# Filler matmuls moved from a recurrence into an inversion, and two areas joined to the panel buffers earlier

## The chip, the cores and the metric

One Trainium2 chip, all 8 cores, each core running the same program on its own tokens and half of the output. The metric is device time in microseconds (us) of the slowest core, as the median of several executions. The profile is one execution, seen on its slowest core (core 3).

## The reference

One layer of a hybrid encoder over 256 tokens of width 2048, in float32: an input projection feeds a sliding-window attention and an RWKV-7 time mix, whose outputs are gated, added and projected; then a cross attention to 256 memory tokens, then a SwiGLU. Cut to what matters:

```python
h = x
hn = rms_norm(h, norm_mix)
q, k, v, p_rwkv, gates = split(hn @ w_in)
o_att  = window_sink_attention(rope(q), rope(k), v) @ w_att_o
o_rwkv = rwkv7_time_mix(p_rwkv, ...) @ w_rwkv_o          # a recurrence over tokens, 16 heads of 64
g_att, g_rwkv = split(sigmoid(gates))
h = h + (g_att * o_att + g_rwkv * o_rwkv) @ w_mix_out
h = h + memory_cross_attention(rms_norm(h), rms_norm(mem), w_xq, w_xkv, w_xo)
h = h + swiglu(rms_norm(h), w_ffn_in, w_ffn_out)

def wkv7_scan(r, w, k, v, a, b):                        # inside rwkv7_time_mix, one step per token
    sa = einsum('bhij,bhj->bhi', state, a_t)
    state = state * w_t + sa[..., None] * b_t + v_t[..., None] * k_t
    y = einsum('bhij,bhj->bhi', state, r_t)
```

## The kernel before

**Weights as panels.** All weights are cut into 232 panels of 128 x 2048 floats (1024 KB), in the order in which TensorE uses them (`ORDER`): the input projections, then from panel 31 on xg, r, g2 (41), gates (42 to 73), att_o (74 to 81), rwkv_o (82 to 89), mix and xk (90 to 109), xv, xq, xo (to 121), ffn (122 to 209) and out (210 to 231). SyncE issues them in that order, one DMA each (line 383 for most). A panel needs a place: `RING` = 8 places in the tile `ring`, and `LATE` areas, which are parts of other tiles that are no longer needed. `JOINS` says which panel is the first one in each area; every other panel takes the place whose last panel is the oldest (`SLOT`, `BEFORE`). Ahead of each DMA SyncE waits until the panel that lay there has been used (`panel_used`), or, for the first one in an area, until the step that last read the area is done. SyncE doesn't pass a panel over: what stands behind a wait waits too.

**The chunked recurrence.** The 256 tokens are four chunks of 64. Inside each chunk a triangular matrix is inverted for 16 heads, doubling the block size in five levels. A level has eight steps on TensorE in the order x0, x1, z0, x2, z1, x3, z2, z3 (32 small matmuls each, line 522); ScalarE copies each x out of PSUM (line 950) and VectorE merges each z into MTT (line 1473). x reads the tiles MT (first half of MTT) and T (A1, part of the tile vecs), z reads TT (second half of MTT). Behind level 1 stand nrb, nrk and bonus. Then the recurrence over chunks: w_c (makT, which is A2 in vecs, with the values, and from chunk 1 on the state; lines 821 and 822), which VectorE copies (line 1559); u_c (TT with the copy of w, line 522), which ScalarE copies (line 950); s_c (lines 834 and 835), from which VectorE makes the state (line 1569, or 1566 and 1567). Each of these needs the one before. In place of the last s stands y (lines 841 to 843), whose first reader is VectorE's line 1574; then a layer norm, yT (line 849) and the products with w_rwkv_o.

**Fills.** So that TensorE has something to do while copies run, it takes independent work in between: a list of generators (`fillers`) with the projections xg, r, g2, gates and att_o, 112 pairs of matmul steps in all. `FILLS` says how many pairs stand ahead of each step, and `FILLED` adds them up. In gates and att_o a pair is four matmuls of 128 x 512 (line 493), and two pairs use one panel. One chunk of 512 output columns (eight pairs in gates, four in att_o) is followed by a turn (line 476), which transposes it. Pairs 33 to 96 are gates, 97 to 112 att_o. Before the change 37 pairs are done ahead of the inversion, 84 when it ends and 106 when y starts. What is left behind yT runs there at once.

**The plan for the areas.** `used_before(step)` estimates from `FILLED` up to which panel TensorE is before a step; `JOINS` adds the number of places to it:

```python
def used_before(step):
    n = FILLED[step]
    return AT_PANEL["xg"][0] + (n // 2 if n <= 4 else 2 + (n - 4) // 3 if n < 28 else 10 + n // 32 + max(n - 32, 0) // 2)
```

Before, `JOINS` is 58, 59, 60 (A3, kT, vT, behind level 1), 81, 82 (first half of MTT, A1, behind the inversion), 122 (the gates, behind mix), 131 (second half of MTT, which until then holds the keys of the cross attention), 132, 133 (hn) and 138 (A2).

GpSimd issues two loads of its own from another queue: x_own (512 KB) behind the inversion (line 422) and the memory tokens (2048 KB) behind y (line 426).

Of the kernel before, what the change touches and what calls it, by code (L numbers as in the profile page):

```python
# [39 lines left out]
NCH = S // CH  # L40
# [10 lines left out]
XH, XD, XL = 4, 128, 256  # L51
# [5 lines left out]
LEVELS = 6  # L57
# [4 lines left out]
PW = TILES * P  # L62
RING = 8
# [9 lines left out]
AT_PANEL = {n: [i for i, m in enumerate(ORDER) if m == n] for n in dict.fromkeys(ORDER)}  # L73
# [22 lines left out]
def narrow_uses(name):  # L96

    uses = []
    for c in range(NARROW[name][0]):
        uses.append(f"{name}_raw{c}")  # L100
        if c % 2 or c == NARROW[name][0] - 1:
# [6 lines left out]
FILLS = {n: 2 for n in ["ma0", "ma1", "ma2", "ma3", "mak0", "mak1", "mak2", "mak3", "fb0", "fb1", "fb2", "sc0", "sc1", "fk0",  # L108
                        "fk1", "fk2"]}
# [3 lines left out]
FILLS |= {"x0_2": 3, "x0_3": 3, "x0_5": 3}  # L113
for _c in range(NCH):
    FILLS |= {f"w{_c}": 2, f"u{_c}": 2, (f"s{_c}" if _c < NCH - 1 else "y"): 2}
FILLS |= {"w0": 0, "mak3": 1, "yT": 3}


# [40 lines left out]
# [4 lines that stand above are left out]
# [1 line left out]


JOINS = [used_before("bonus") + RING + n for n in (1, 2, 3)] + [used_before("w0") + RING + n for n in (4, 5)]
JOINS += [AT_PANEL["mix"][-1] + 14, AT_PANEL["xv"][2] + 15, AT_PANEL["xv"][3] + 15, AT_PANEL["xv"][3] + 16,
          AT_PANEL["xo"][-1] + 17]
LATE = len(JOINS)
SLOT, BEFORE = [], []  # L170
_held = {}
# [27 lines left out]
class Taken:  # L199


    n = 0
# [35 lines left out]
def block_kernel(nc, a, out):  # L238
    ctx = ExitStack()
    with ctx:  # L240
        def sb(name, *shape, dt=F):
            return ctx.enter_context(nc.sbuf_tensor(name, [P, *shape], dt))

        def sem(name):
            return ctx.enter_context(nc.semaphore(name))

        s = {n: sem(n) for n in SEMS}
# [17 lines left out]
        A1, A2, A3, A4, tmp = (vecs[:, n, :, :] for n in range(5))  # L265
        pinc, pend, ybon = sb("pinc", PAIRS, CH), sb("pend", PAIRS, NCH), sb("ybon", PAIRS, CH)
        with ExitStack() as early:
# [7 lines left out]
        gT, yq, qT, rT = sb("gT", PAIRS, CH), sb("yq", PAIRS, HD), sb("qT", PAIRS, CH), sb("rT", PAIRS, CH + 1)  # L275
# [11 lines left out]
        flat = lambda ap: ap.rearrange("p a b -> p (a b)")  # L287
        cut = lambda ap, n0, n, k: ap[:, n0:n0 + n].rearrange("p (k t) -> p k t", k=k)
# [4 lines left out]
        MTf, Xf = flat(MTT[:, :, :]), X[:, :, :, :].rearrange("p a b c -> p (a b c)")  # L293
        k_squares, A2f = A4, flat(A2)
# [5 lines left out]
        gf = flat(gates[:, :, :])  # L300
        aqk, arot, probsT = gf[:, 0:768], gf[:, 768:1536], cut(gf, 1024, 1024, 8)
        scores_sb = cut(Xf, 0, 8 * P, 8)
        kTf, vTf, rTf = (flat(t[:, :, :]) for t in (kT, vT, rT))
        kx, kx_r = cut(MTf, 2 * XH * XL, XH * XL, XH), MTf[:, 3 * XH * XL:4 * XH * XL]
        h = cut(Xf, 0, KD * CH, KD)
        xq, xq_r = cut(rTf, 0, XH * CH, XH), rTf[:, XH * CH:2 * XH * CH]
        xp, xpT, ox = cut(A2f, 0, 512, 2), cut(A2f, 512, 512, 4), cut(A2f, 1024, 256, XH)
        h_sq, hn2 = cut(late34, 0, 1024, KD), cut(late34, 1024, 1024, KD)
        sil = late34[:, 2048:2560].rearrange("p (b n) -> p b n", b=2)
        h_own, res = late34[:, 2560:3072], late34[:, 3072:3584]  # L310
# [1 line left out]
        chf, hnf = flat(chain[:, :, :]), flat(hn[:, :, :])  # L312
        hid, mem_sums = cut(chf, 0, KF * CH, KF), cut(chf, KF * CH, 4 * XL, 4)
        vx = cut(chf, 0, 2 * XH * XD, 2)
        v_tmp = cut(chf, 8 * PAIRS * CH, 2 * S, 2)

        step_done = lambda step: (s["work_done"], WORK[step] + 1)
        used = lambda name: (s["panel_used"], AT_PANEL[name][-1] + 1)
        late = [(flat(A3), step_done("nrb")), (kTf[:, 0:PW], step_done("nrk")),
                (vTf[:, 0:PW], (work_free[WORK["bonus"] % 4], WORK["bonus"] // 4 + 1)),  # L320
                (MTf[:, 0:PW], step_done(f"x3_{LEVELS - 1}")), (flat(A1), step_done(f"x3_{LEVELS - 1}")), (gf, used("mix")),
                (MTf[:, PW:2 * PW], step_done("xs")), (hnf[:, 0:PW], used("xv")), (hnf[:, PW:2 * PW], used("xv")),
                (A2f[:, 0:PW], used("xo"))]
        slot = lambda i: ring[:, SLOT[i], :] if SLOT[i] < RING else late[SLOT[i] - RING][0]
        four_wide = lambda i: slot(i).rearrange("p (n k f) -> p k n f", n=4, k=KW)
        two_wide = lambda i: slot(i).rearrange("p (n k f) -> p k n f", n=2, k=GW)
# [1457 lines left out]
```

How the kernel before makes its waits and increments, by code:

```python
    def link(self, ins):  # L222
        ins.then_inc(self.sem, 1)
        self.n += 1
        self.eng.wait_ge(self.sem, self.n)
# [124 lines left out]
        @block.sync  # L350
        def _(sp):
            for j, (k0, k1) in enumerate(X_PIECES):
                sp.dma_start(hn[:, k0:k1, :], a["x"][:, k0:k1, :]).then_inc(x_in[j], 16)
                if j == 0:
                    sp.dma_start(slot(0), a["panels"][0]).then_inc(panel_full[0], 16)
            for i in range(1, PANELS):
                if i == SPLIT[0] + 1:
                    sp.dma_start(cst[:, :], a["constants"]).then_inc(s["const_in"], 16)
                if BEFORE[i] is not None:
                    sp.wait_ge(s["panel_used"], BEFORE[i] + 1)
                elif i in JOINS:
                    done_with, count = late[SLOT[i] - RING][1]
                    sp.wait_ge(done_with, count)
# [15 lines left out]
                elif i == PANELS - 1:  # L379
                    sp.dma_start(slot(i)[:, 0:PW // 2], src[:, 0:PW // 2]).then_inc(s["last_half"], 16)
                    sp.dma_start(slot(i)[:, PW // 2:PW], src[:, PW // 2:PW]).then_inc(panel_full[SLOT[i]], 16)
                else:
                    sp.dma_start(slot(i), src).then_inc(panel_full[SLOT[i]], 16)
            sp.wait_ge(s["final"], 1)
            sp.dma_start(out, res).then_inc(s["stored"], 16)
            sp.wait_ge(s["stored"], 16)
# [1 line left out]
        @block.gpsimd  # L388
# [26 lines left out]
                small_load(m - KD // 2 - 2)  # L415
            pool.wait_ge(s["const_in"], 16)
            pool.wait_ge(s["panel_used"], SPLIT[-1] + 1)
```

## Time and profile before

| | us |
|---|---|
| median of 3 runs | 832.5 (830.54 to 832.61) |
| the profiled execution | 831.47 |
| its span on the slowest core, core 3 | 829.4 (all cores: 824.0 to 829.4) |
| TensorE busy (matmuls) | 718.5, 87% of the span |
| VectorE, ScalarE, GpSimd busy | 237.4, 177.3, 48.3 |
| moved by DMA | 250.02 MB, mean 301 GB/s |
| chain that ended last | TensorE 58%, DMA 34%, VectorE 5% |

Span is from the first to the last instruction of a core; 2.1 us of the execution lie around it. Matmuls are pipelined and the profiler models their ends, so the time from one start to the next is the safer measure. In rows of instructions PE is TensorE, DVE VectorE, ACT ScalarE, POOL GpSimd and SP SyncE; SPq is SyncE's queue of issues; out<-in names the tiles.

### The profile page before, as it was taken

The page shows a single profiled execution, that of the slowest core. Times are in us where ns is not written, and L with a number is a line of the kernel's source. Part 1 is how long each engine was busy: PE and PEld are TensorE (multiplying, and loading weights), DVE is VectorE, ACT ScalarE, POOL GpSimd, SP SyncE. Part 2 cuts the span into 40 slices and gives each one's busy share as a digit, 9 for nine tenths or more (in the row PEclk, how much of TensorE's full clock was granted, in tenths as well). Part 3 has the DMA queues.
Part 4 walks back from the last instruction along what each step waited for, and adds up shares of the span by engine and source line. Part 5 has one row for each costly group of instructions (what it writes and reads, how often), then busy time and mean ns, then how long its engine had stood idle before and what let it go on. Part 6 is the DMA issues. An engine that isn't in the chain of part 4 may idle for free.

```text
span 829.4 us, 14354 instructions; the slowest of 8 cores (824.0 to 829.4 us)
## 1 busy us (share of the span) xinstructions
PE 718.5 (87%) x6394; PEld 403.5 (49%) x6394; DVE 237.4 (29%) x360; ACT 177.3 (21%) x294; POOL 48.3 (6%) x46
## 2 busy tenths in 40 slices
PE   4999999999999999998999999998666666667665
PEld 3877879455655555664465786442212212212111
DVE  3739956864413231113710252200000000000000
ACT  4474844032322111120300212210000000000000
POOL 0445322000000000000000000000000000000000
PEclk9999999999999999999999999999999999998999
DMA  9975556997598998999999999999999999999995
GB/s 281 337 238 186 164 158 226 297 333 259 169 292 293 324 308 292 305 331 288 330 347 344 338 331 340 343 343 326 340 346 337 334 337 345 341 328 344 344 343 195
DMA packets 44397, 250.02 MB, mean 301 GB/s; under 512 B 3952, under 2 KB 4080, under 8 KB 17840
## 3 DMA queue, kind: packets, MB, share of 16 engines
q1 hardware_dynamic: 43744, 246.14, 88.8%
q0 software_dynamic: 448, 2.88, 1.4%
q8 instruction: 51, 0.84, 0.4%
q10 hardware_dynamic: 144, 0.08, 0.1%
q14 instruction: 10, 0.08, 0.0%
HBM read 248.83 MB, written 0.26 MB: 300 GB/s over the span
## 4 chain that ended last, share of the span: by engine, by line
PE 58%; DMA 34%; DVE 5%; ACT 1%; issue 1%; SPq 0%; ACTq 0%; DVEq 0%
PE st L493 21%; DMA ring<-in_panels 12%; PE mb L522 7%; PE st L465 6%; DMA MTT<-in_panels 4%; DMA hn<-in_panels 4%; DMA ring<-in_out_panels 4%; DMA kT<-in_panels 4%; DMA gates<-in_out_panels 4%; PE st L896 4%; PE st L551 3%; PE st L553 2%; PE st L552 2%; PE st L649 2%; PE st L476 2%; DMA hn<-in_x 2%
## 5 line engine op out<-in xcount | busy, mean ns | idle before, releaser
L493 PE MATMUL st<-ring,vecs 128*64 128x512 f32 x360 | 86.5, 611 | 25.3 <-DMA ring<-in_panels 24.8
L1666 DVE TENSOR_TENSOR chain<-st,vecs 128x256 f32<-128x256 f32 x11 | 4.7, 424 | 228.6 <-ACT vecs L1281 228.6
L493 PE MATMUL st<-ring,hn 128*64 128x512 f32 x272 | 67.7, 607 | 0.0
L493 PEld LDWEIGHTS st<-ring,vecs 128*64 128x64 f32 x360 | 25.2, 139 | 76.8 <-issue 46.0
L971 ACT ACTIVATE by_tokens<-st,rs 128x512 f32<-128x512 f32 x23 | 15.8, 687 | 196.1 <-PE st L493 196.1
L971 ACT ACTIVATE by_tokens<-st 128x512 f32<-128x512 f32 (+1 forms) x34 | 19.8, 583 | 177.1 <-PE st L493 174.2
L465 PE MATMUL st<-hn,ring 128*128 128x256 f32 (+1 forms) x256 | 45.7, 339 | 10.7 <-DMA ring<-in_panels 9.3
L551 PE MATMUL st<-whi,xhi 128*128 128x512 f32 x128 | 51.3, 401 | 2.3 <-DVE wlo L1335 1.7
L553 PE MATMUL st<-wlo,xhi 128*128 128x512 f32 x128 | 50.0, 391 | 0.0
L552 PE MATMUL st<-whi,xlo 128*128 128x512 f32 x128 | 49.9, 390 | 0.0
L1010 ACT ACTIVATE whi<-ring 128x512 fp32r<-128x512 f32 x64 | 40.1, 631 | 43.1 <-PE st L553 41.6
L476 PEld LDWEIGHTS st<-cst,by_tokens 128*64 128x64 f32 x816 | 34.2, 141 | 29.2 <-issue 25.7
L465 PEld LDWEIGHTS st<-hn,ring 128*128 128x128 f32 x256 | 39.8, 197 | 17.0 <-DMA ring<-in_panels 9.3
L1335 DVE TENSOR_TENSOR wlo<-ring,whi 128x512 fp32r<-128x512 f32 x48 | 34.8, 740 | 15.7 <-ACT whi L1010 14.6
L493 PE MATMUL st<-vecs 128*64 128x512 f32 x120 | 28.9, 600 | 11.8 <-DMA vecs<-in_panels 11.8
L1473 DVE COPY_PREDICATED MTT<-lvl,mb 128x512 f32<-128x512 int32 x24 | 17.5, 729 | 70.6 <-PE mb L522 70.6
L476 PE MATMUL st<-cst,by_tokens 128*64 128x64 f32 x816 | 34.2, 226 | 1.5 <-ACT by_tokens L971 1.5
L409 POOL TENSOR_TENSOR wlo<-ring,whi 128x512 fp32r<-128x512 f32 x16 | 25.9, 1620 | 81.1 <-ACT whi L1010 81.1
L551 PEld LDWEIGHTS st<-whi,xhi 128*128 128x128 f32 x128 | 24.0, 188 | 9.3 <-DVE wlo L1335 3.4
L493 PE MATMUL st<-hn,vecs 128*64 128x512 f32 x80 | 19.8, 618 | 9.0 <-DMA hn<-in_panels 9.0
L522 PEld LDWEIGHTS mb<-vecs,MTT 64*64 64x64 f32 x640 | 20.2, 134 | 14.7 <-issue 14.6
L522 PEld LDWEIGHTS mb<-MTT,X 64*64 64x64 f32 x640 | 20.2, 134 | 14.0 <-issue 13.8
(342 smaller groups left out, 974.8 us busy)
## 6 DMA issues: line engine op xcount, KB each, us to landing
ring<-in_panels SPq DMA_DIRECT2D x138, 1024.0 KB, 15.3
vecs<-in_panels SPq DMA_DIRECT2D x23, 1024.0 KB, 20.9
MTT<-in_panels SPq DMA_DIRECT2D x14, 1024.0 KB, 31.8
kT<-in_panels SPq DMA_DIRECT2D x10, 1024.0 KB, 20.4
vT<-in_panels SPq DMA_DIRECT2D x10, 1024.0 KB, 18.8
hn<-in_panels SPq DMA_DIRECT2D x10, 1024.0 KB, 33.4
ring<-in_out_panels SPq DMA_DIRECT2D x8, 1024.0 KB, 33.5
gates<-in_panels SPq DMA_DIRECT2D x5, 1024.0 KB, 32.9
```

The costliest lines, as they stand in the source:

```text
L409: pool.tensor_tensor(as_tiles(wlo[:, t, :]), slot_wide(m)[:, t, :, :], as_tiles(whi[:, t, :].bitcast(F)), SUB)\
L465: last = mm(dst(i), w[:, (i * kd + k) * P:(i * kd + k + 1) * P], moving(k), start=k == 0, stop=k == kd - 1)
L476: last = mm(b[halves[i % 2], at * CH:(at + 1) * CH], by_tokens[:, n % 2, i * CH:(i + 1) * CH], stack, start=True, stop=True)
L493: last = mm(b[halves[k % 2], :], tokens(k), w[:, k % KW * NC:(k % KW + 1) * NC], start=k < 2, stop=k >= kd - 2)
L522: last = mm(dst[q, :], left[q, :], right[q, :], **(flags or dict(start=True, stop=True)))
L551: mm(b[n][:, :], x_hi, whi[:, t, :], start=k == 0, stop=False)
L552: mm(b[n][:, :], x_lo, whi[:, t, :], start=False, stop=False)
L553: last = mm(b[n][:, :], x_hi, wlo[:, t, :], start=False, stop=k == KD - 1)
L896: last = mm(b[:, j * P:(j + 1) * P], memn[:, k, t * P:(t + 1) * P], w[:, k * P:(k + 1) * P], start=k == 0, stop=k == KD - 1)
L971: go(by_tokens[:, n % 2, 0:w], bank(f"{name}_raw{c}")[:, 0:w], ACT.Copy, scale=1.0 if scale is None else scale)\
L1010: go(as_tiles(whi[:, t, :]), slot_wide(m)[:, t, :, :], ACT.Copy).then_inc(s["w_hi"], 1)
L1335: v_.tensor_tensor(as_tiles(wlo[:, t, :]), slot_wide(m)[:, t, :, :], as_tiles(whi[:, t, :].bitcast(F)), SUB)\
```

## The change

It does four things. The fills ahead of w, u, s and y go from two pairs to none. The fills ahead of each z product of the inversion go from one pair to two. Two areas join the panel places within the recurrence: A2 when w3 is done, and the second half of MTT when u3 is done (before, they joined behind xo and xs). So that they are free then, what lay there later is put elsewhere: the keys of the cross attention (kx, kx_r) into the tile chain, its probabilities and outputs (xp, xpT, ox) into gT, yq and qT. 104 pairs are now done when the inversion ends, and none is added until y is done; then yT's three, and five behind it. `used_before` gives 80 for w0, u3 and y, and `JOINS` becomes 60, 61, 62, 92, 93 (the same five areas as before), 94 (A2), 95 (second half of MTT), 124 (gates), 134 and 135 (hn).

```diff
 for _c in range(NCH):
     FILLS |= {f"w{_c}": 2, f"u{_c}": 2, (f"s{_c}" if _c < NCH - 1 else "y"): 2}
+for _l in range(1, LEVELS):
+    FILLS |= {f"{n}_{_l}": 2 for n in ("z0", "z1", "z2", "z3")}
+for _c in range(NCH):
+    FILLS |= {f"w{_c}": 0, f"u{_c}": 0, (f"s{_c}" if _c < NCH - 1 else "y"): 0}
 FILLS |= {"w0": 0, "mak3": 1, "yT": 3}
...
 JOINS = [used_before("bonus") + RING + n for n in (1, 2, 3)] + [used_before("w0") + RING + n for n in (4, 5)]
-JOINS += [AT_PANEL["mix"][-1] + 14, AT_PANEL["xv"][2] + 15, AT_PANEL["xv"][3] + 15, AT_PANEL["xv"][3] + 16,
-          AT_PANEL["xo"][-1] + 17]
+JOINS += [used_before("u3") + RING + 6, used_before("y") + RING + 7]
+JOINS += [AT_PANEL["mix"][-1] + 16, AT_PANEL["xv"][3] + 17, AT_PANEL["xv"][3] + 18]
...
-        kx, kx_r = cut(MTf, 2 * XH * XL, XH * XL, XH), MTf[:, 3 * XH * XL:4 * XH * XL]
...
-        xp, xpT, ox = cut(A2f, 0, 512, 2), cut(A2f, 512, 512, 4), cut(A2f, 1024, 256, XH)
+        xp, xpT, ox = cut(flat(gT[:, :, :]), 0, 512, 2), cut(flat(yq[:, :, :]), 0, 512, 4), cut(flat(qT[:, :, :]), 0, 256, XH)
...
+        kx, kx_r = cut(chf, 2 * XH * XL, XH * XL, XH), chf[:, 3 * XH * XL:4 * XH * XL]
...
-                (MTf[:, 0:PW], step_done(f"x3_{LEVELS - 1}")), (flat(A1), step_done(f"x3_{LEVELS - 1}")), (gf, used("mix")),
-                (MTf[:, PW:2 * PW], step_done("xs")), (hnf[:, 0:PW], used("xv")), (hnf[:, PW:2 * PW], used("xv")),
-                (A2f[:, 0:PW], used("xo"))]
+                (MTf[:, 0:PW], step_done(f"x3_{LEVELS - 1}")), (flat(A1), step_done(f"x3_{LEVELS - 1}")),
+                (A2f[:, 0:PW], step_done("w3")), (MTf[:, PW:2 * PW], step_done("u3")), (gf, used("mix")),
+                (hnf[:, 0:PW], used("xv")), (hnf[:, PW:2 * PW], used("xv"))]
```

## Rows read from the trace of the kernel before

**Rows 1.** Busy time by stage: stretch, length, engines (x instructions), clock, DMA share, GB/s

```profile
0.00:229.00 229.00, 215.26 (x1668) 155.11 (x1670) 144.38 (x229) 103.50 (x176) 47.25 (x44) 1.00 0.75 241
229.00:329.50 100.50, 99.77 (x1678) 58.05 (x1676) 27.89 (x39) 20.02 (x33) 0.42 (x1) 1.00 0.93 300
329.50:376.20 46.70, 44.25 (x794) 28.37 (x796) 6.26 (x11) 6.66 (x10) 0.13 (x1) 1.00 0.96 321
376.20:390.00 13.80, 11.75 (x102) 5.24 (x104) 8.05 (x14) 1.29 (x3) 0.53 (x1) 0.88 0.90 271
390.00:541.00 151.00, 147.99 (x1024) 90.61 (x1022) 45.83 (x58) 27.07 (x41) 0.00 (x0) 1.00 1.00 338
541.00:823.00 282.00, 197.57 (x1118) 65.38 (x1114) 4.24 (x10) 18.18 (x31) 0.00 (x0) 0.99 0.99 335
```

**Rows 2.** TensorE's waits, 376 to 823 us: us in total, times, longest

```profile
PE st L493 <- DMA ring<-in_panels: 24.8, 25, 1.5
```

**Rows 3.** SyncE's issues in order of time, 335 to 337 us: start, us

```profile
335.80 0.33 SPq L383 DMA_DIRECT2D vecs<-in_panels  x1
336.17 0.43 SPq L383 DMA_DIRECT2D MTT<-in_panels  x1
336.64 0.43 SPq L383 DMA_DIRECT2D vecs<-in_panels  x1
```

**Rows 4.** TensorE in order of time, inversion, 309 to 327 us

```profile
309.82 2.80 PE L493 MATMUL st<-ring,hn 128*64 128x512 f32 x12
312.54 1.15 PE L522 MATMUL mb<-vecs,MTT 64*64 64x64 f32 x32
...
321.97 1.08 PE L493 MATMUL st<-ring,hn 128*64 128x512 f32 x4
322.88 0.63 PE L476 MATMUL st<-cst,by_tokens 128*64 128x64 f32 x16
323.45 1.15 PE L522 MATMUL mb<-vecs,MTT 64*64 64x64 f32 x32
324.52 1.08 PE L493 MATMUL st<-ring,hn 128*64 128x512 f32 x4
325.53 1.15 PE L522 MATMUL mb<-MTT,X 64*64 64x64 f32 x32
```

**Rows 5.** TensorE in order of time, recurrence, 329 to 381 us

```profile
329.80 1.15 PE L822 MATMUL mb<-hn,vecs 64*64 64x64 f32 x32 [1.03 <-DVE MTT L1473]
...
332.74 1.15 PE L522 MATMUL mb<-chain,MTT 64*64 64x64 f32 x32
...
335.69 0.34 PE L834 MATMUL mb<-chain 64*64 64x64 f32 x4
...
371.63 0.33 PE L841 MATMUL mb<-chain,rT 64*64 64x64 f32 x2
...
380.94 1.15 PE L849 MATMUL mb<-cst,chain 64*64 64x64 f32 x32 [2.05 <-DVE chain L1583]
```

**Rows 6.** VectorE in order of time, 328 to 377 us

```profile
328.82 0.72 DVE L1473 COPY_PREDICATED MTT<-lvl,mb 128x512 f32<-128x512 int32 x1 [1.36 <-PE mb L522]
330.98 0.69 DVE L1559 COPY chain<-mb 128x512 f32<-128x512 f32 x1 [1.44 <-PE mb L822]
337.86 0.69 DVE L1569 TENSOR_TENSOR chain<-mb,pend 128x512 f32<-128x512 f32 x1 [6.18 <-PE mb L835]
...
349.12 0.69 DVE L1566 TENSOR_TENSOR chain<-mb,chain 128x512 f32<-128x512 f32 x1 [6.18 <-PE mb L835]
349.84 0.69 DVE L1567 TENSOR_TENSOR chain<-chain,pend 128x512 f32<-128x512 f32 x1
...
376.20 0.69 DVE L1574 TENSOR_REDUCE cst<-mb 128x8 f32<-128x512 f32 x1 [9.40 <-PE mb L843]
```

**Rows 7.** ScalarE's first copy of a u

```profile
333.94 0.60 ACT L950 ACTIVATE chain<-mb 128x512 f32<-128x512 f32 x1 [8.70 <-PE mb L522]
```

**Rows 8.** The page's count of DMA packets

```profile
DMA packets 44397, 250.02 MB, mean 301 GB/s; under 512 B 3952, under 2 KB 4080, under 8 KB 17840
```

**Rows 9.** GpSimd's load of the memory tokens

```profile
376.46 0.53 POOL L426 DMA_DIRECT2D hn<-in_mem  x1 [46.83 <-PE mb L843]
```

## The prediction

> **What bounds the kernel now.** I read first the busy times by stage [rows 1]. The last stage, 541 to 823 us, is set by the panel stream: TensorE is busy 197.57 of 282 us, the DMA engines 0.99 of it at 335 GB/s. From 390 to 541 both are full: TensorE 147.99 of 151 us, DMA 1.00 at 338 GB/s. So from 390 us on the stream never rests, and the end comes when the last panel has landed, plus a tail that the change doesn't touch. A panel is 1024 KB, 1.0486 MB; at (151 x 338 + 282 x 335) / 433 = 336 GB/s it takes 3.12 us. That TensorE waits for panels, not the reverse, in the last stage shows in its list of waits: the longest group is DMA into the ring, 25 times, 1.5 us at most [rows 2].
>
> Before 390 us TensorE sets the pace: 99.77 of 100.5 us in the inversion, 44.25 of 46.7 in the recurrence, while the DMA engines reach 300 and 321 GB/s [rows 1]. A panel can be asked for only when SyncE finds a free place for it, so what counts there is how many panels have been loaded when the recurrence ends, and when that is. I call that moment Y: 376.2 us, when VectorE starts on y [rows 6].
>
> Next I looked at SyncE, which issues panels strictly in order. Two areas, the first half of MTT and A1, are free once x3 of level 5 is done, some way ahead of z3_5, which ends before 328.82 us [rows 6]. Yet their panels 81 and 82 are issued at 336.17 and 336.64, right behind panel 80 at 335.80 [rows 3], which waited for a ring place that a fill had to free. An area that is free helps only when SyncE's turn comes to it.
>
> **The change, part by part.**
>
> *Twenty more fills in the inversion* (z0 to z3, five levels). One pair in front of a product takes 324.52 to 325.53, 1.01 us; three take 309.82 to 312.54, 2.72 us. So each added pair costs (2.72 - 1.01) / 2 = 0.86 us, and nothing hides it, as TensorE has 0.7 us of idle time in the whole stage [rows 1, 4]. 20 x 0.86 = 17.2 us. One chunk is eight pairs and ends in a turn: 321.97 to 323.45 with one, 1.48 instead of 1.01, so 0.47 each [rows 4]; at 104 pairs instead of 84 there are nine turns instead of six, 1.4 us. Together 18.6 us (17 if turns are hidden, 20 if the three pairs are a lucky row).
>
> *Twenty-two fills out of the recurrence.* It lasted from 329.80 [rows 5] to Y, 46.4 us. Without fills each product waits for a copy of the one before. From the rows: w0 to its copy 1.18, copy 0.69, from the end of a VectorE instruction to the matmul it releases 0.26 (329.54 to 329.80): 2.13 to u0 [rows 5, 6]. u0 to its copy 1.20, copy 0.60, 0.26: 2.06 to s0 [rows 5, 7]. s0 to VectorE 2.17, one instruction 0.69, 0.26: 3.12; in the later chunks a second instruction of 0.69 and a step of 0.03 make it 3.84, and w, now of 64 matmuls like s, takes 3.12 to u. Chunk 0 is 2.13 + 2.06 + 3.12 = 7.3; chunks 1 and 2 3.12 + 2.06 + 3.84 = 9.0 each; then 3.12 + 2.06 = 5.2 to y, and y 4.6 as it stands (371.63 to 376.20) [rows 5, 6]. Sum 35.1 us instead of 46.4: 11.3 saved (10 to 13; the upper end if the issue gaps that stand in these rows don't come back). So Y moves by 18.6 - 11.3 = +7.3 us, to 383.5.
>
> *The panels.* Pairs 33 to 96 use the 32 gates panels, 42 to 73; the pairs up to 104 use att_o panels 74 to 77. So at w0 panel 77 is the last one used, and it frees the place of panel 88. Panel 89 goes where 78 lies, 90 where 79 and 91 where 80 lies; those are used by the second fill pair ahead of yT and by pairs behind yT. The two areas of the older plan are now panels 92 and 93, the two new ones 94 and 95: all four stand behind 89 in SyncE's order. So from w0 (348.4) until Y + 1.9 nothing is issued, and when the last few panels have landed the stream is dry, for some 25 us, in which only x_own is left to move. What waits behind 89 on SyncE is every later panel; the four areas lie free and empty meanwhile. GpSimd's two loads (x_own, memory tokens) have their own queue and go on. TensorE has what it needs until rwkv_o (82 to 89), so nobody notices yet; what is late is the whole stream.
>
> How many panels is that? Up to Y the kernel before moved 229 x 241 + 100.5 x 300 + 46.7 x 321 GB/s x us = 100.3 MB [rows 1]. Of it x (2.1), x_own (0.52), constants, masks, parameters and positions (0.84) and some 0.4 of instructions aren't panels (the shapes give them; all that isn't panels is 250.02 - 232 x 1.0486 = 6.75 MB [rows 8]); the rest is 96.4 MB, 92.0 panels. The changed kernel has 89 at its Y. Three panels fewer, less what the 92nd still has in flight: 2.5 to 3.0, I take 2.75, or 8.6 us.
>
> *The start after Y.* The memory tokens (2 MB) are asked for 0.3 us after Y [rows 9]. Before, the 13.8 us behind Y ran at 271 GB/s [rows 1], which is 2.7 us lost against 336. Now the start is from nothing (about 2 us until bytes flow), 89 joins at Y + 1.9, 90 behind yT (380.94 is Y + 4.7, so about Y + 6.9), 91 at Y + 8.5, then 92 to 95 at once. I take the same 2.7 us lost: 0, between -1 and +2.
>
> *The rest*: xp, xpT, ox and the keys only lie elsewhere, with instructions of the same shape: 0. The pairs left behind yT are five instead of three, 1.7 us of TensorE, which makes it 9 us late in all. That costs nothing at the end, since the stream is later by more and TensorE has 84 us of idle time after 541 to catch up with it [rows 1]; if the stream were not late, those 9 us would still be under that idle time.
>
> Sum: 7.3 + 8.6 + 0 = +15.9. At the ends: 17 - 13 + 7.8 - 1 - 1 = +10 (the last 1 for a fuller queue from 390 on), and 20 - 10 + 9.4 + 2 = +21. The profiled execution took 831.5 (829.4 of span), the median of the runs shown is 832.5. 831.5 + 15.9 = 847.4; I say **847**, and 841 to 853 for this case.
>
> *The clock.* The trace has one fall near here: TensorE idles 2.05 us before yT [rows 5], and the mean granted clock of 376.2 to 390 is 0.88 [rows 1], so some 3.3 us at the lower of the two levels, 1.2 GHz, and up to 1.7 us lost. In the last stage it also works in bursts with waits between, 70% busy, and the clock stays at 0.99. The recurrence without fills would be busy some 22 of 35 us with gaps of 0.9 to 1.8 us, near that last stage; I take no fall. The Trainium skill (TensorE: Matmul & The Clock Gate, section "HAM oscillation — how this bites in real kernels") tells of bursts between waits for data where the engine starts each burst on the throttled clock. By that rule the recurrence's matmuls would take twice as long, and the sum would be about 870 instead of 847; the row of the last stage speaks against it, the one of 376.2 to 390 for it.
>
> **The rivals.**
>
> *The clock falls in the recurrence.* If each of the four chunks has one fall, 4 x 1.7 = 7 us; if all of it runs at 1.2 GHz, its matmuls (1.1 + 6 x 2.1 + 4 x 1.1 + 4.6 = 23 us) cost 23 more. Y takes all of that, and the stream with it, as it waits for Y: 854 to 870. For it: the fall after a single idle 2.05 us. Against: gaps here are shorter, and a slower TensorE is also a busier one. Chance 0.13.
>
> *Eighty panels are used at w0, not 77* (the other side). The plan's own count for w0 is 80. If it holds, the places of 89 to 91 are free at w0, SyncE goes on to 92 and 93 at once and to 94 and 95 after the last w and u, and in 35 us (11 panels at 3.12) all seven land. Then 96 panels are in at Y, four more than before: -12.5, with +7.3 for Y: -5, so 826. It decides from 94.3 panels at Y on. Against it: the count of pairs, and [rows 3], where the same plan came late for its areas. Chance 0.06.
>
> *The stream's pause is hidden.* TensorE is full from 390 to 541, and the stream has a lead there; if that lead covers the pause, the end stays within 2 us: 832. Against it: behind 541 TensorE waits for panels all the way [rows 1, 2], so a later stream is a later end. Chance 0.04.
>
> **How the numbers follow.** Forecast 0.72, with 841 to 853. The clock 0.13, up to 870, of which I keep the lower third in the range. A loss of 3 to 9 us (a second pair that costs less, a recurrence that shrinks more) 0.05. The last two rivals 0.06 and 0.04. Range 840 to 858. A measurement of this kernel tells 0.3%, 2.5 us. Faster 0.06, same 0.05 (the hidden pause and a little of the small losses), slower 0.89.
>
> **What would show it.** In the profile after: w0 at about 348 and y's first reader at about 383; gaps of about 1 us before each u and s and 1 to 1.8 before w, in place of fills; no panel issued by SyncE between w0 and the fills ahead of yT, then 92 to 95 in one go behind 91; a DMA share far under 0.5 in the last 20 us before Y; from Y + 15 on 336 GB/s to the end. I am wrong if SyncE issues 92 to 95 during the recurrence, if the inversion grows by much less than 17 us, or if the granted clock of the recurrence is well under 1.

## The result and the profile after

The changed kernel takes **850.0 us**, median of 4 runs (848.9 to 851.1), against 832.6 us for the kernel before on the same chip: ratio **1.022, 95% interval 1.020 to 1.024**, 17.5 us by the medians. The forecast was 847, between 841 and 853. The profiled execution took 851.1 us with a span of 847.8, so the span grew by 18.4 us (829.4 before). Its slowest core is core 6; in the kernel before it was core 3. Lines of the code lie 4 further down after than before (L493 is L497).

By stages, core 6 of the changed kernel (columns as in [rows 1]; the cuts lie at w0, at Y, 13.6 us behind Y, and at 541):

```profile
0.00:229.00 229.00, 214.97 (x1668) 154.82 (x1670) 144.38 (x229) 103.65 (x176) 46.00 (x44) 1.00 0.79 240
229.00:348.20 119.20, 118.20 (x1806) 65.36 (x1803) 27.97 (x39) 22.87 (x38) 0.55 (x1) 1.00 0.98 325
348.20:386.40 38.20, 26.32 (x642) 24.91 (x644) 6.23 (x9) 3.67 (x5) 0.00 (x0) 0.87 0.27 92
386.40:400.00 13.60, 12.02 (x124) 5.49 (x126) 7.91 (x14) 1.41 (x3) 0.53 (x1) 1.00 0.78 242
400.00:541.00 141.00, 137.97 (x964) 86.41 (x962) 45.59 (x58) 24.72 (x38) 0.00 (x0) 1.00 1.00 339
541.00:840.00 299.00, 205.00 (x1170) 67.58 (x1168) 4.67 (x11) 20.54 (x34) 0.00 (x0) 1.00 0.99 338
```

Against [rows 1] the first stage is the same, the inversion ends 18.4 us later (348.23 for 329.80), and in the recurrence the DMA engines fall from 0.96 and 321 GB/s to 0.27 and 92 GB/s. From 400 us on they are full to the end, at the rate of before or a little above it (339 and 338 GB/s for 338 and 335). So whatever the change cost is there at 400 us, and the stream carries nearly all of it to the end.

The page draws the hole. This is its row of bytes over 40 slices of 21 us; the 18th, 360 to 381 us, moved 2 GB/s:

```profile
GB/s 265 331 255 168 181 165 225 299 321 262 175 316 303 334 341 342 308 2 195 334 344 349 334 332 341 347 346 321 345 342 346 329 339 346 346 330 342 343 344 206
```

SyncE's issues in order of time, 335 to 402 us (start, length of the group, in which the waits between its issues are counted):

```profile
336.86 58.56 SPq L387 DMA_DIRECT2D ring<-in_panels  x7
395.46 1.57 SPq L387 DMA_DIRECT2D MTT<-in_panels  x1
397.08 1.88 SPq L387 DMA_DIRECT2D vecs<-in_panels  x2
399.01 0.65 SPq L387 DMA_DIRECT2D MTT<-in_panels  x1
```

and its waits from 340 to 400 us (total, times, longest):

```profile
SPq L387 <- PE st L497: 56.2, 6, 41.8
```

One wait of 41.8 us, for a fill (L497), where [rows 3] had issues a third of a microsecond apart and the longest wait of this stretch was 4.8 us. Panel 88 is the last one issued ahead of it, at 346.2; 89 follows at 388.31. On every core 89 panels have landed at Y and panel 89 is issued 1.9 us later. The two older areas (MTT, vecs) and the two new ones (vecs, MTT) all come behind it, from 395.46 on, though two of them had been free since the inversion.

TensorE from w0 on, the first matmuls of each step (in brackets the idle time before and what ended it); it answers to [rows 5]:

```profile
348.23 1.15 PE L826 MATMUL mb<-hn,vecs 64*64 64x64 f32 x32 [1.03 <-DVE MTT L1477]
350.25 1.15 PE L526 MATMUL mb<-chain,MTT 64*64 64x64 f32 x32 [0.88 <-DVE chain L1563]
352.18 0.34 PE L838 MATMUL mb<-chain 64*64 64x64 f32 x4 [0.78 <-ACT chain L954]
...
355.15 0.34 PE L825 MATMUL mb<-chain,vecs 64*64 64x64 f32 x4 [0.88 <-DVE chain L1573]
...
361.49 0.45 PE L838 MATMUL mb<-chain 64*64 64x64 f32 x4 [0.78 <-ACT chain L954]
361.65 0.49 PE L839 MATMUL mb<-hn,vecs 64*64 64x64 f32 x4
```

w0 to u0 is 2.02 us, u0 to s0 1.93, s0 to w1 2.97: the three steps of the forecast (2.13, 2.06, 3.12), each a little shorter. The last two rows show what the forecast had put at nothing: in s1 groups of four matmuls take 0.49 us and start 0.21 us apart, where those of s0 took 0.33 and started 0.12 apart. The granted clock is at 1.2 GHz there. It falls three times between w0 and Y on this core, from about 361.6, 371.8 and 382.1 us, 3.4 us each time. Hence the 0.87 in the stage's row; the kernel before has no fall in its recurrence on any core.

VectorE's first read of y, which I called Y, and GpSimd's load behind it; they answer to the last row of [rows 6] and to [rows 9]:

```profile
386.44 0.69 DVE L1578 TENSOR_REDUCE cst<-mb 128x8 f32<-128x512 f32 x1 [6.81 <-PE mb L847]
```

```profile
386.70 0.53 POOL L430 DMA_DIRECT2D hn<-in_mem  x1 [38.64 <-PE mb L847]
```

So Y moved by **+10.2 us** (376.20 to 386.44), and from Y to the end of the span it is 461.4 us instead of 453.2, **+8.2 us**. These are the slowest core of each kernel; over the eight cores the mean of Y moved by 8.9 us.

In the last part TensorE waits for panels as before. Its waits for DMA from 386 to 840 us (total, times, longest), the line that [rows 2] shows:

```profile
PE st L497 <- DMA ring<-in_panels: 31.7, 30, 1.8
```

### The profile page after: what moved, and what is told of

Read it like the earlier page. It is cut to its first block, busy times and chain, and to the rows that moved or that the text cites. A ratio compares the mean times of both kernels' runs of the same rounds, so it can differ in the third digit from the quotient of the medians.

```text
span 847.8 us, 14354 instructions; the slowest of 8 cores (838.4 to 847.8 us)
## 1 busy us (share of the span) xinstructions
PE 718.4 (85%) x6394; PEld 405.9 (48%) x6394; DVE 237.4 (28%) x360; ACT 177.4 (21%) x294; POOL 47.1 (6%) x46
## 4 chain that ended last, share of the span: by engine, by line
PE 58%; DMA 33%; DVE 5%; ACT 1%; issue 1%; SPq 0%; ACTq 0%; DVEq 0%
PE st L497 21%; DMA ring<-in_panels 8%; PE mb L526 7%; PE st L469 6%; DMA gates<-in_panels 4%; DMA kT<-in_out_panels 4%; DMA vT<-in_panels 4%; DMA hn<-in_panels 4%; DMA MTT<-in_out_panels 4%; DMA MTT<-in_panels 4%; PE st L900 3%; PE st L555 2%; PE st L557 2%; PE st L556 2%; PE st L653 2%; PE st L480 2%
## 5 line engine op out<-in xcount | busy, mean ns | idle before, releaser
L497 PE MATMUL st<-ring,vecs 128*64 128x512 f32 x312 | 74.5, 602 | 31.7 <-DMA ring<-in_panels 31.7
L497 PE MATMUL st<-ring,hn 128*64 128x512 f32 x272 | 65.9, 604 | 0.0
L497 PEld LDWEIGHTS st<-ring,vecs 128*64 128x64 f32 x312 | 20.3, 136 | 76.4 <-DMA ring<-in_panels 41.7
L469 PE MATMUL st<-hn,ring 128*128 128x128 f32 (+1 forms) x224 | 38.2, 331 | 11.0 <-DMA ring<-in_panels 9.6
L1477 DVE COPY_PREDICATED MTT<-lvl,mb 128x512 f32<-128x512 int32 x24 | 17.5, 730 | 88.7 <-PE mb L526 88.7
L469 PEld LDWEIGHTS st<-hn,ring 128*128 128x128 f32 x224 | 33.5, 196 | 15.6 <-DMA ring<-in_panels 9.6
L497 PE MATMUL st<-vecs 128*64 128x512 f32 x128 | 30.8, 601 | 8.6 <-DMA vecs<-in_panels 8.6
L497 PE MATMUL st<-MTT,vecs 128*64 128x512 f32 x80 | 19.3, 600 | 9.4 <-DMA MTT<-in_panels 9.4
L497 PE MATMUL st<-ring,chain 128*64 128x512 f32 x80 | 19.4, 604 | 9.3 <-DMA ring<-in_out_panels 8.8
## 6 DMA issues: line engine op xcount, KB each, us to landing
vT<-in_panels SPq DMA_DIRECT2D x10, 1024.0 KB, 32.2
```

The costliest lines, as they stand in the source:

```text
L469: last = mm(dst(i), w[:, (i * kd + k) * P:(i * kd + k + 1) * P], moving(k), start=k == 0, stop=k == kd - 1)
L497: last = mm(b[halves[k % 2], :], tokens(k), w[:, k % KW * NC:(k % KW + 1) * NC], start=k < 2, stop=k >= kd - 2)
```

## The experiments

Twelve kernels ran, in three groups of four, each group on one chip with its own runs of the kernel before. These chips granted a lower TensorE clock than the one of the result (over the changed kernel, run again in group 2, a mean of 0.94 to 0.96, not 0.99; in group 1 the fills alone had 0.96 on cores 0 to 3 and 0.98 on cores 4 to 7), and the kernel before took 841.0, 847.2 and 852.1 us there; so only ratios are compared, within a group where two kernels are set against each other. Where numbers of landed panels, w0 and Y stand below without a fence, they are worked out from the issue and landing times in the trace of each core.

**Group 1: which part costs it, and can it be mended?** The theory on record: SyncE stands at panel 89, whose place only a fill behind Y frees, and areas that join behind 89 cannot help. The rivals are that the areas themselves cost or give something, and that the gaps in TensorE's work do.

*The fills alone*: the new fills, with the areas and join points of the kernel before.

```diff
-JOINS += [used_before("u3") + RING + 6, used_before("y") + RING + 7]
-JOINS += [AT_PANEL["mix"][-1] + 16, AT_PANEL["xv"][3] + 17, AT_PANEL["xv"][3] + 18]
+JOINS += [AT_PANEL["mix"][-1] + 14, AT_PANEL["xv"][2] + 15, AT_PANEL["xv"][3] + 15, AT_PANEL["xv"][3] + 16,
+          AT_PANEL["xo"][-1] + 17]
...
```

> The new fills with the old areas: no join within the recurrence. Theory A (SyncE stands at panel 89 until yT's fills, so areas that join behind it are of no use until then): as slow as the changed kernel, 849 to 853, SyncE idle from w0 to Y + 2 in the same way. Rival B (the two areas give something, and the fills alone cost more): over 854. Rival C (the areas or the moved keys cost something): under 846.

Measured: 851.2 us, 1.0116 [1.0092, 1.0141]. It has 89 panels at Y on all eight cores and issues panel 89 1.8 to 1.9 us after Y, as the whole change does. Its ratio is that of the whole change in group 2 (1.0126), within the intervals. With the next run, where the areas alone cost nothing, the loss is that of the fills.

*The areas alone*: the old fills, the two new areas.

```diff
-for _l in range(1, LEVELS):
-    FILLS |= {f"{n}_{_l}": 2 for n in ("z0", "z1", "z2", "z3")}
-for _c in range(NCH):
-    FILLS |= {f"w{_c}": 0, f"u{_c}": 0, (f"s{_c}" if _c < NCH - 1 else "y"): 0}
```

> The old fills with the new areas, joined at 94 and 96 by the plan's formula. Theory A: Y stays at 376, SyncE reaches 94 only about 11 us behind Y, so little changes: 829 to 833. Rival C (the areas or the moved keys cost something): 835 or more. Rival D (two places more are worth two panels of lead, 6 us, wherever they join): 826 to 828.

Measured: 838.8 us, 0.9973 [0.9958, 0.9987], 2.2 us faster than before. 90 to 91 panels have landed at Y. The areas are worth a quarter of a per cent with the old fills.

*The areas put where SyncE can reach them*: the whole change, but the areas that are free during the recurrence become panels 89 to 92, ahead of the first panel that needs a fill's place. The list in full:

```diff
+JOINS = [60, 61, 62, 89, 90, 91, 92, 124, 134, 135]
```

> The changed kernel with the four areas joined three panels earlier, at 89, 90 (first half of MTT, A1), 91 (A2) and 92 (second half of MTT), and nothing else. Theory A: 89 and 90 are issued at w0, 91 and 92 behind w3 and u3, four panels more are in or under way at Y, 4 x 3.12 = 12.5 us less: 836 to 841. Rival E (the clock's falls in the recurrence and the later Y are all of the loss): 848 to 851 as before.

Measured: 851.5 us, 1.0121 [1.0096, 1.0146]. **No gain in the time: the theory's reverse missed.** But the time is that of the slowest core, and the two halves of this chip part here. On cores 4 to 7, whose clock was 0.98, the mean span over the runs is 839.4 us against 845.1 with the fills alone, 5.7 less; on cores 0 to 3, at 0.96, it is 844.1 against 844.8. The trace shows the same: on cores 4 to 7 panel 131 lands 7.6 us earlier than with the fills alone and panel 230 still 7.5 us earlier, and the stretch in which group 2 loses the lead stays full. Core 5, 500 to 545 us (columns as in [rows 1]):

```profile
500.00:520.00 20.00, 20.00 (x186) 19.11 (x185) 5.59 (x8) 2.99 (x5) 0.00 (x0) 1.00 1.00 342
520.00:545.00 25.00, 23.47 (x201) 12.05 (x201) 6.84 (x11) 7.40 (x12) 0.00 (x0) 1.00 0.99 340
```

So the remedy gains where TensorE has its clock, and the slower half hides it. Group 2 runs it again, beside the change, on a chip whose halves are both at 0.95.

*The gaps kept warm*: the whole change, and one more matmul of 128x384 on constants ahead of each w (from chunk 1 on), u, s and y, into a bank that the step then overwrites; its product is used by nothing.

```diff
+def warm(b):
+    mm(b[:, 0:384], ones, cst[:, 0:384], start=True, stop=True)
```

> The changed kernel with one matmul of 128x384 on constants ahead of each w (from chunk 1 on), u, s and y, into the PSUM bank that the step then overwrites; it uses no panel and its result is not used. Theory A: the granted clock of the recurrence stays near 1, Y comes 2 to 4 us earlier, and the time falls by as much: 846 to 848. Rival E: the falls carry most of the loss, under 842. Rival F (the matmuls don't fit into the gaps): 851 or more.

Measured: 848.4 us, 1.0082 [1.0058, 1.0107], against 1.0116 [1.0092, 1.0141] for the fills alone; the whole change as it is was not run in this group. From w0 to Y, core 3 of the fills alone (columns as in [rows 1]):

```profile
351.10:387.20 36.10, 24.51 (x642) 23.09 (x644) 6.23 (x10) 3.67 (x5) 0.00 (x0) 0.91 0.24 82
```

and core 3 with the warm gaps:

```profile
352.30:384.60 32.30, 30.66 (x664) 23.55 (x666) 6.23 (x9) 3.67 (x5) 0.00 (x0) 1.00 0.33 112
```

22 matmul instructions more (each of the eleven products is two), and the stage is 3.8 us shorter: granted clock 1.00 instead of 0.91. No core falls below full clock from w0 to Y, and Y − w0 is 31.7 to 33.4 us over the eight; with the fills alone it is 32.2 to 36.1. Mean Y is 2.0 us earlier. The time is 2.8 us less, but the two intervals overlap, so the gain in time is not clear of noise here.

**Group 2: why do panels that come earlier not help?** The change again, the areas in reach again, the two remedies together, and the areas in reach with the old fills.

> The changed kernel once more, so that the other kernels can be set against it on one chip. On a chip like the first, ratio to before 1.022; on one like that of the four runs ahead of this, where the kernel with the new fills alone had 1.012, also 1.012 (1.009 to 1.015) by theory A, since the areas are reached too late; under 1.006 if the two areas are of use.

Measured: 858.3 us, 1.0126 [1.0098, 1.0154]; 89 panels at Y, mean Y − w0 37.2 us.

> The four areas joined at 89 to 92, once more, beside the changed kernel. Theory A: panel 92 lands some 12 to 15 us earlier than in the changed kernel, but 93 to 95 now wait for the places of 78 to 80 in its stead, so that of 12.5 us between 6 and 12 are left: 0.7% to 1.4% faster than the changed kernel on the same chip. Rival E (later Y and clock are all): no difference.

Measured: 858.0 us, 1.0131 [1.0109, 1.0152]: no gain again. The pause at 89 is shortened and the panels do come earlier: 91 to 93 have landed at Y, and on the mean over the cores panel 131 lands at 525.2 instead of 534.7 us. But from panel 131 to panel 230 it takes 316.0 us instead of 306.6. A lead of 9.5 us is won and 9.4 are lost behind it. Where, core 5 of both shows. The change again, 500 to 545 us (columns as in [rows 1]):

```profile
500.00:520.00 20.00, 20.00 (x158) 17.52 (x156) 7.39 (x5) 3.04 (x5) 0.00 (x0) 0.89 1.01 339
520.00:545.00 25.00, 23.47 (x204) 15.64 (x200) 6.25 (x10) 5.88 (x11) 0.00 (x0) 0.96 0.99 342
```

The areas in reach:

```profile
500.00:520.00 20.00, 20.00 (x152) 15.77 (x149) 10.20 (x5) 3.04 (x5) 0.00 (x0) 0.91 1.01 344
520.00:545.00 25.00, 23.47 (x176) 16.48 (x176) 4.96 (x8) 4.00 (x7) 0.00 (x0) 0.89 0.66 214
```

and its SyncE, in order of time:

```profile
505.64 0.33 SPq L385 DMA_DIRECT2D vT<-in_panels  x1
514.36 17.53 SPq L385 DMA_DIRECT2D ring<-in_panels  x3
531.93 0.90 SPq L385 DMA_DIRECT2D hn<-in_panels  x2
539.14 0.33 SPq L385 DMA_DIRECT2D ring<-in_panels  x1
```

From 505.97 to 531.93 us SyncE issues three panels. All places are full: TensorE is busy with xv without a break (20.00 of 20.00 us, each of its panels takes 8 to 9 us), and a place comes free only when xv has used a panel. A stream that is ahead arrives there with nothing left to ask for and runs dry (once 131 or 132 has landed, no panel is under way on any core). A stream that is late runs through. The change again issues on the same terms (four waits for xv, 33.7 us in all), but has one to three panels still under way at its lowest point. What the early panels gain is so handed back until TensorE has done xv; and TensorE is no earlier: its last matmul of xv starts at 533.8 us on the mean, and at 532.3 in the change again. Part of the lead is lost even earlier: panels 93 to 95 wait for the places of 78 to 80 (3.9 to 4.6 us a panel from 92 to 100, not 3.1).

> Both at once: areas at 89 to 92, and the matmuls on constants in the gaps of the recurrence. Theory A: the two gains add, as one is panels at Y and the other is Y itself: a further 2 to 4 us below the areas in reach alone, still 2 to 8 us slower than before. Rival: no gain over the areas in reach alone, if the clock's falls don't move the end.

Measured: 851.2 us, 1.0059 [1.0036, 1.0082], 6.8 us under the areas in reach, more than expected. Two of the eight cores still have one fall between w0 and Y, the others none. Mean Y is 387.5 instead of 393.5 us, 6.0 earlier; from panel 131 to 230 it is 315.9 us, as without the warm matmuls. Here the end follows Y nearly one to one, through the moment when TensorE frees xv's places.

> The fills of the kernel before, with the new areas, and every area joined at the panel that SyncE has reached when it comes free: 57, 58, 59 behind level 1, 79, 80 behind the inversion, 90 behind w3, 92 behind u3. Theory A: Y stays at 376 and the stream is one or two panels further ahead there, and fuller in the 14 us behind Y: 3 to 7 us faster than before, 0.4% to 0.8%. Rival: within 0.2% of before, if in the old fills no panel waits for a place long enough to leave the DMA engines idle.

Its edit: the old fills, and `JOINS = [57, 58, 59, 79, 80, 90, 92, 124, 134, 135]`. Measured: 844.3 us, 0.9968 [0.9951, 0.9984], 0.3% faster than before, under the expected gain. Panel 92 lands at 384 to 392 us, but from 130 to 135 a panel takes 3.8 to 5.4 us: the same dry spell at xv. It and the areas alone are the versions that beat both kernels, by 0.3%.

**Group 3: the two halves of the fills, and the price of one place.** The rival that group 2 left (G in the expectations): what TensorE loses sets the end as much as the panels at Y do.

*The recurrence emptied, the inversion left as it was*: the second loop of the change alone, old areas.

> Of the change only the empty recurrence: one pair ahead of each z as before, the old areas; the 22 pairs run behind yT instead. Theory A (what counts is the time for which SyncE has no free place, and how many panels are in by then): at w0 panel 67 is the last one used, so the stream stands at 79 from about 331 on until Y + 2, some 368; behind it 153 panels and the memory tokens are still to come, 155 x 3.12 us and a tail of 8: 860 on a chip like the first, ratio to before 1.028 to 1.038, worse than the whole change. Rival G (the second pair at z is what costs): ratio under 1.012, less than the whole change.

Measured: 873.8 us, 1.0259 [1.0222, 1.0295], more than the whole change in group 2 (1.0126; the interval meets that of the result, 1.020 to 1.024), though TensorE reaches Y at 364 to 377 us on the eight cores, mostly earlier than the kernel before on the chip of the result (373 to 378). 79 panels have landed at Y on all of them. Core 0's waits of SyncE, 300 to 420 us, and its stages from w0 on:

```profile
SPq L385 <- PE st L495: 106.3, 28, 35.8
```

```profile
332.30:364.50 32.20, 21.50 (x642) 20.25 (x644) 6.24 (x10) 3.67 (x5) 0.00 (x0) 1.00 0.13 44
364.50:400.00 35.50, 32.75 (x234) 12.88 (x236) 7.44 (x13) 5.67 (x9) 0.53 (x1) 0.91 0.80 272
400.00:541.00 141.00, 137.48 (x824) 88.39 (x822) 39.91 (x48) 20.61 (x31) 0.00 (x0) 0.87 1.00 342
```

44 GB/s during the recurrence, then full: the loss by panels in its pure form. Its recurrence takes 32.2 us on seven cores without a fall of the clock.

*The z products doubled, the recurrence left filled* (until the 112 pairs run out), old areas.

> Of the change only the second pair ahead of each z, the old areas; the recurrence keeps its two pairs a step until the eight that are left have run out (ahead of u0, s0, w1 and u1). Theory A: these four fills free the places of 78 to 81, so the stream goes on until about 370 and four or five panels more than in the changed kernel are in at Y; TensorE is as late as in the changed kernel. 0.3% to 0.9% slower than before, less than the changed kernel. Rival G (the second pair at z is what costs): as slow as the changed kernel, 1.2% or more.

Measured: 869.6 us, 1.0204 [1.0168, 1.024], where the theory on record expected under one per cent: **it missed, the rival held.** 95 panels are issued before SyncE stands, six more than in the changed kernel, and the stream is dry all the same. SyncE, core 6, whose Y is 403.7 us:

```profile
370.29 0.51 SPq L385 DMA_DIRECT2D MTT<-in_panels  x1
370.84 0.68 SPq L385 DMA_DIRECT2D vecs<-in_panels  x1
374.31 0.33 SPq L385 DMA_DIRECT2D ring<-in_panels  x1
417.93 0.33 SPq L385 DMA_DIRECT2D vecs<-in_panels  x1
```

43 us without an issue: all places hold panels of products that only come behind y. Then it is dry a second time at xv, 515 to 545 us of the same core:

```profile
515.00:545.00 30.00, 30.00 (x231) 24.86 (x228) 13.35 (x10) 3.67 (x6) 0.00 (x0) 0.91 0.75 251
```

TensorE 30.00 of 30.00 us, the DMA engines 0.75. Here the panels are early, TensorE is late, and TensorE sets the end.

*One place less*, for the areas in reach and for the change (the gates' area joins at panel 150 instead of 124):

> The areas at 89 to 92, but the gates' area joins at panel 150 instead of 124, so that one place less is there while xv is computed. Theory H (the lead that the areas in reach give is lost at xv, where TensorE uses a panel in 7 us and all 16 places are full, so the stream stands at 131 until hn comes free): one panel less of lead, 2.5 to 4 us slower than with the areas in reach: ratio to before about 1.016 to 1.018, and the longest pause of the stream moves to panels 129 to 131. Rival: no difference, 1.013, if the pause there has another cause.

> The changed kernel with the gates' area at panel 150 instead of 124. Theory H: its stream is three panels or so behind that of the areas in reach at xv and has one to three issues outstanding there, so one place less costs it 0 to 2 us: ratio to before 1.012 to 1.015. Rival (a place is worth the same to every one of these kernels): 2.5 to 4 us, as with the areas in reach.

Measured: 866.7 us, 1.0185 [1.0141, 1.0228], and a ratio of 1.017 [1.0121, 1.0218]. Set against 1.0131 and 1.0126 of group 2, on another chip, that is 0.5% and 0.4% for a place, some 4 us, but in both pairs the intervals overlap, so this price is an indication only. I had expected the first to lose more than the second; the pair does not tell them apart. What the traces do tell: in the areas in reach the dry spell moves forward by a panel, to 130, and now the change, too, has no panel under way once 131 or 132 has landed, on every core. Its own margin at xv on these chips was less than one place.

## Why the prediction was right or wrong, by its own steps

**The inversion, +18.6 us: right.** w0 moved by 18.4. A product behind one pair starts 1.00 us after it (338.69 to 339.69; 1.01 before); a second pair makes it 1.87 (335.74 to 337.61), so 0.87 for a pair, the term of the sum. The rows of core 6, which answer to [rows 4]:

```profile
334.66 1.15 PE L526 MATMUL mb<-vecs,MTT 64*64 64x64 f32 x32
335.74 1.94 PE L497 MATMUL st<-ring,qT 128*64 128x512 f32 x8
337.61 1.15 PE L526 MATMUL mb<-MTT,X 64*64 64x64 f32 x32
338.69 1.08 PE L497 MATMUL st<-ring,qT 128*64 128x512 f32 x4
339.69 1.15 PE L526 MATMUL mb<-vecs,MTT 64*64 64x64 f32 x32
```

**The recurrence, 35.1 us: this is the term that was mis-sized**, 38.2 on the slowest core, 33.7 to 38.2 over the cores, 35.9 on their mean. Two errors of opposite sign lie in it. Without a fall of the clock the steps take 32.2 us (the emptied recurrence alone), 2.9 under my sum: y takes 3.2 us where I had left 4.6, a row that held an issue gap of 1.1 us, and the other steps are 0.1 to 0.15 us shorter each. Then "I take no fall" failed: three falls of 3.4 us each to 1.2 GHz on core 6; over the cores one or more falls of 3.4 to 10.2 us, 3.4 to 13.7 us in all. The stage's granted clock of 0.87 is one of the signs that the prediction named for being wrong, "well under 1". From 32.2 to 38.2 it is 6 us on core 6: three stretches at half speed, and one gap of 1.16 us inside w1 in which TensorE's issue stood. The Trainium skill (TensorE: Matmul & The Clock Gate, section "HAM oscillation — how this bites in real kernels") describes bursts behind waits for data that begin on the throttled clock; the trace agrees for 10 of the 38 us on core 6, not for the rest. So the 870 that I had worked out was too far and my zero too near. That the gaps have a part in the falls is shown: with a small product in each gap none is left with the areas out of reach, and two on eight cores with them in reach. The gaps alone don't bring them, as the emptied recurrence alone has the same gaps and one fall on eight cores.

**Y, +7.3: 3 us short**, for that reason alone (+10.2). That the time, 850, still lies near the 847 is in part luck: without the 2.9 us that the steps took less than my sum, the falls would have made it about 853.

**The panels, +8.6, and the start, 0: right in mechanism; the sum, 8.2, is right because smaller misses cancel.** The used panels at w0 were counted rightly, so that 88 is the last one issued, 89 stands until Y + 1.9, 92 to 95 come in one go, and 89 panels are in at Y, where before 90 or 91 had landed and the next was under way. Y to the end took 8.2 us more. The start behind Y cost a little rather than nothing: 242 GB/s over 13.6 us is 3.8 us lost against 336, for 2.7 before, so +1.1. By the stage rows 97.2 MB had been moved at Y (229 x 240 + 119.2 x 325 + 38.2 x 92 GB/s x us) instead of 100.3, about three panels or 9 us, a little more than my 2.75. The two make about 10; some 2 us of that come back later, for which 338 GB/s instead of 335 behind 541 us [rows 1] is enough. My range had 1 us for it, the sum nothing.

**The rivals.** That eighty panels are used at w0 and that the pause is hidden are both excluded by the wait of 41.8 us and by [rows 1] against the stages above. The falling clock was half right: about 6 us of falls, less 2.9 of shorter steps, gave 850 rather than 854.

**What the experiments took from the theory behind it.** I had reasoned that the end is set by how many panels are in at Y. For the changed kernel on the chip of the result that fits: through xv its stream never has fewer than five panels under way, so every panel missing at Y is missing at the end. But as a rule it fell on the other chips. Give the changed kernel its three panels back and its time gains nothing (the areas in reach, but for cores 4 to 7 of group 1), give it six and it is still 2% slower than before (double z). A second limit stands behind the first, on those chips almost as near: the time at which TensorE works off xv, with only so many places to hold the lead until then. The change moved both, the panels at Y by 8 us and TensorE by 10. The traces tell how far apart the two limits lie, by the mean time from the last matmul of xv to the landing of panel 230: it is 307.4 us in group 2 where the stream has run dry at xv (the areas in reach) and 309.0 in the change again, but 320.9 in the changed kernel on the chip of the result. There the panels set the end, with some 13 us to go to the second limit; in group 2 it is under 2. With both remedies (the areas in reach and the warm gaps) 1.3% becomes 0.6%. The warm gaps without the areas in reach gave 0.8% on another chip, with an interval that overlaps, so what each adds to the other is not shown.

**What stays open.** Why the clock falls in the changed kernel's recurrence on every core of the result and of group 2, but on one core of eight only when the recurrence alone is emptied: the instructions from w0 to Y are the same, the DMA share is low in both. Whether the areas in reach would have gained on the chip of the result, whose TensorE ran at full clock in xv, was not run there; cores 4 to 7 of group 1 and the 320.9 us above speak for it. And why the ratio there is 1.022 and here 1.012 to 1.013 is argued, not shown: at the lower clock the kernel before may be held by xv itself, as the areas alone are on cores 0 to 3, which have no panel under way once 132 has landed. The two halves of group 1's chip point the same way: the mean span grows with the fills alone by 1.2% on cores 0 to 3 (clock 0.96) and by 1.6% on cores 4 to 7 (0.98).

## What to carry to other kernels

Fill work does two things, it covers waits and it frees buffers; before moving it, write down which buffer each piece frees and what SyncE, which asks strictly in order, will stand at when that piece is gone: an area that is free helps only ahead of that point. A lead of a prefetch is worth only what the buffers can hold through the next stretch that uses panels slowly, so check the next such stretch before counting the lead as time. And where a chain of small products is left with waits of a microsecond, look at the granted clock before summing its steps.

## What the runs showed of the hardware

The granted clock fell to 1.2 GHz within a chain whose waits between bursts were only 0.8 to 1.6 us, for 3.4 to 10.2 us at a time, and a product of 128x384 in each of these waits removed every fall in that stage on all eight cores: 22 instructions more, 3.8 us less on one core. With the areas in reach the same products left one fall on each of two cores. I had taken waits that short to be safe because the last stage, 70% busy in bursts, stays at 0.99.

The same program is granted different clocks on different chips: the changed kernel's cores show 0.985 to 0.995 on one and 0.938 to 0.960 on another, there 0.92 and 0.89 in stretches in which TensorE is busy without a break (419.7 to 500 and 500 to 520 us of core 5, 79.89 of 80.3 and 20.00 of 20.00 us). Within one chip the halves can differ too: the fills alone have 0.96 on cores 0 to 3 and 0.98 on cores 4 to 7. A change whose worth hangs on TensorE keeping ahead of its panels need not have the same ratio on both: the areas in reach gain 5.7 us on one half and 0.7 on the other.
